# Stick-breaking scores: the causal mask added by VectorE on the way out of the banks, not by products on TensorE

## The chip, the cores and the metric

The kernel runs on one core of one Trainium2 chip. The metric is the device time of one execution in microseconds (us), as the median over runs. Before the change it is 1194.4 us (three runs, 1193.21 to 1194.78).

## The reference, cut to what matters

The program is one sequence of layers over 256 tokens of width 1024: a latent-attention layer with its MLP, a sliding-window layer with its MLP, and a last layer with three branches side by side (an RWKV-7 recurrence, stick-breaking attention, attention to a memory), a gated merge of the three and a convolutional feed-forward. Everything is float32. The change touches only the scores of the stick-breaking attention, eight heads of width 64, in two blocks of 128 queries:

```python
z = jnp.einsum('bhqd,bhkd->bhqk', qb, kb).astype(jnp.float32) * scale
mask = s_idx[None, :] < t_idx[:, None]          # a key strictly before the query
log_1mb = jnp.where(mask, jax.nn.log_sigmoid(-z), 0.0)
log_between = lax.cumsum(log_1mb, axis=3, reverse=True) - log_1mb
attn = jnp.where(mask, jnp.exp(jax.nn.log_sigmoid(z) + log_between), 0.0)
outs.append(jnp.einsum('bhqk,bhkd->bhqd', attn.astype(v.dtype), vb))
```

`q` and `k` are normalised per head first. The kernel gets the mask by adding -1e30 to a score that is not allowed: then its exponential is zero and its softplus is zero.

## The kernel before, in words

**Weights.** 321 slots of 128 x 1024 are streamed once, in order, through a ring of four buffers (`raw`). SyncE loads a slot as soon as VectorE has cut the one that held the buffer. ScalarE makes the high part (`whi`, line 1346), VectorE the low part (`wlo`, line 1882), and TensorE forms each product in three passes (lines 627, 630, 631; with the activations as the stationary side, line 664). Each queue is written out by hand, so every engine runs its instructions in the order of the text, and semaphores order the engines.

**Banks.** Small results go round four PSUM banks (`work`) in the order of the list `RESULTS`: `open_result` waits until the result four places earlier in the list has been drained, `close_result` marks the result as filled, `wait_filled` and `drain` are the reader's side. The four `acc` banks serve the so-called fills: `fill(i)` is one projection of the normed input (8 x 3 passes) that TensorE runs between pieces of the recurrence and of the attention, with its own evacuation `fill_evac(i)` on ScalarE and the cut of a later slot, `fill_cut(i)`, on ScalarE and VectorE.

**Scores.** On TensorE `sbz(c)` (line 1047) makes the scores of the heads 2c and 2c+1, each in a bank of its own. Keys stand on the partitions. Columns 0 to 255 hold keys 0 to 127 against all 256 queries, columns 256 to 383 hold keys 128 to 255 against queries 128 to 255. Into each of the two diagonal squares (columns 0 to 127 and 256 to 383) a product of the identity and the constant `notyet` adds the mask (line 1056). `sbz` opens both banks before its first product. `sbz(0)` runs inside the second half of the recurrence, ahead of `fill(19)` and of the result `("end1", "y")`; `sbz(1)` to `sbz(3)` run one after the other behind the two products `lorag`, and `fill(20)`, the sums `ystat` (line 738), the spreads `memspread` (line 750), `yspread` (line 1219) and `fill(21)` follow.

**Who takes the scores out.** The even heads are taken by ScalarE (lines 1734 and 1735, a copy with a scale per partition), the odd ones by VectorE (lines 2257 and 2258), both into `z8`, scaled by the reciprocal norm of the key. VectorE then forms |z| per head into `e8` (line 2351), ScalarE exp(-|z|) (line 1740) and, in a second run over the heads, ln(1 + that) (line 1762), VectorE the softplus (line 2392). TensorE sums it over the keys (lines 1227 to 1229), VectorE subtracts (line 2418), ScalarE takes the exponential (line 1771), TensorE multiplies by the values (lines 1236 and 1237).

Of the kernel before, what the change touches and what calls it, by code (L numbers as in the profile page):

```python
# [20 lines left out]
ACT = mybir.ActivationFunctionType  # L21
ALU = mybir.AluOpType
AX = mybir.AxisListType

P = 128
T = 256
D = 1024
DC = D // P
NEG = -1.0e30
# [30 lines left out]
for _name, _n in PARAMS:  # L60
# [2 lines left out]


CONSTS = [("ident", 128), ("ones", 1), ("causal", 384), ("cos", 256), ("sin", 256), ("blockones", 128), ("fromhere", 128),
          ("before", 128), ("upto", 128), ("notyet", 128), ("before64", 64), ("ident64", 64), ("level", 6 * 64), ("level0t", 64)]
CCOL = {}
NCON = 0
for _name, _n in CONSTS:
# [4 lines left out]
def constants():  # L74

    i = np.arange(P)
    row, col = i[:, None], i[None, :]
    c = {"ident": np.eye(P), "ones": np.ones((P, 1)), "blockones": (row // 64 == col // 64)}
    c["fromhere"] = row >= col
    c["notyet"] = np.where(row >= col, NEG, 0.0)  # L80
    future = np.where(col > row, NEG, 0.0)
    c["causal"] = np.concatenate([future, np.zeros((P, P)), future], 1)
    half = ROPE // 2
    inv = np.float32(10000.0) ** (-np.arange(half, dtype=np.float32) / np.float32(half))
    ang = (np.arange(T, dtype=np.float32)[None, :] * inv[:, None]).astype(np.float32)
    c["cos"] = np.tile(np.cos(ang), (4, 1))
    c["sin"] = np.tile(np.concatenate([-np.sin(ang), np.sin(ang)], 0), (2, 1))
    c["before"] = row < col
    c["upto"] = row <= col

    row, col = row % 64, col[:, 0:64]
    c["before64"] = row < col
    c["ident64"] = row == col
    levels = []
    for l in range(6):
        b = 1 << l
        levels.append((row // (2 * b) == col // (2 * b)) & (row // b % 2 == 0) & (col // b % 2 == 1))
    c["level"] = np.concatenate(levels, 1)
    c["level0t"] = (row // 2 == col // 2) & (row % 2 == 1) & (col % 2 == 0)

    dist = np.arange(384) - 127
    ok = (dist >= 0) & (dist < 128)
    n = np.maximum(dist, 0)
    nf = np.maximum(n, 1).astype(np.float32)
    large = 16 + (np.log(nf / np.float32(16)) / np.float32(math.log(8)) * np.float32(16)).astype(np.int32)
    bucket = np.where(n < 16, n, np.minimum(large, 31))
    onehot = np.zeros((P, 384))
    onehot[:32] = (bucket[None, :] == np.arange(32)[:, None]) & ok[None, :]
    out = np.zeros((P, NCON), np.float32)
    for name, n_ in CONSTS:  # L110
        out[:, CCOL[name]:CCOL[name] + n_] = c[name]
    band = np.zeros((32, 2, 384), np.float32)
    band[:, 0] = onehot[:32]
    band[:, 1] = np.where(ok, 0.0, NEG)[None, :]
    return out, band
# [161 lines left out]
def build(nc, w, xt, x_tok, ln_rows, memt, consts_in, band_in, params_in, lora_in, gate2_in, relb_in, out):  # L277
    ctx = ExitStack()
    with ctx:
# [34 lines left out]
        hst = stat[:, 3, 0:P].rearrange("p (a b) -> p a b", b=32)  # L314
# [25 lines left out]
        with ExitStack() as second:  # L340
            with ExitStack() as inner:
                tensor(inner, "free_yh", [P, 4, T])
                sbk = tensor(inner, "sbk", [P, 4, T])
                memq = tensor(inner, "memq", [P, 4, T])
                tensor(inner, "free_yl", [P, 4, T])
                sbq = tensor(inner, "sbq", [P, 4, T])
# [29 lines left out]
            with ExitStack() as inner:  # L376
                e8 = tensor(inner, "e8", [P, 8, 384])
                with ExitStack() as innermost:
                    z8 = tensor(innermost, "z8", [P, 8, 384])
# [81 lines left out]
        def C(name, width=P, col=0):  # L461
            return con[:, CCOL[name] + col:CCOL[name] + col + width]
# [36 lines left out]
        HALVES = (LOW, HIGH)  # L499
# [20 lines left out]
        def wait_filled(eng, key, it=None, per=0):  # L520
            n = RESULT[key]
            eng.wait_ge(filled[n % 4], n // 4 + 1 if it is None else it * (per // 4) + (n // 4 + 1))
            return work[n % 4]

        def wait_drained(eng, key, it=None, per=0):
            n = RESULT[key]
            eng.wait_ge(drained[n % 4], n // 4 + 1 if it is None else it * (per // 4) + (n // 4 + 1))

        def drain(ins, key):
            ins.then_inc(drained[RESULT[key] % 4], 1)  # L530
# [76 lines left out]
        def _(pe):  # L607
            mm = nc.tensor.matmul
# [183 lines left out]
            bank = open_result(("mlastat", 0))  # L792
            pe.wait_ge(sig("in_sq"), 5)
            for j in range(5):
                dst = bank[:, 0:T] if j < 3 else bank[:, T:2 * T]
                last = mm(dst, ones, hsq(j), start=j in (0, 3), stop=j in (2, 4))
# [3 lines left out]
            bank = open_result(("ckvt", 0))  # L800
            pe.wait_ge(sig("ckv_ready"), 2)
            for t in range(2):
                for c in range(2):
                    last = nc.tensor.transpose(bank[:, t * T + c * P:t * T + c * P + P], ckv[:, c, half(t)], C("ident"))
            close_result(last, ("ckvt", 0))
            pe.wait_ge(sig("cq_cut"), 1)
            for j in range(16):
                bank = open_result(("q", j))
                for k in range(3):
# [3 lines left out]
                    last = cut_product(bank[:, 0:T], SLOT["q"] + s, tile, cqh[:, k, :], cql[:, k, :], k == 0, k == 2, tile == 0)  # L813
                close_result(last, ("q", j))
            for h in range(MLA_H):
                bank = open_result(("qlat", h))
                wait_drained(pe, ("q", h))
                for c in range(2):
# [3 lines left out]
                    last = cut_product(bank[:, c * T:(c + 1) * T], SLOT["uk"] + s, tile, qnh[:, h, :], qnl[:, h, :], True, True, tile == 0)  # L822
# [13 lines left out]
            for kind, h in pipeline(MLA_STEPS):  # L836
                key = ("mla", (kind, h))
                if kind == "s":
                    bank = open_result(key)
                    wait_drained(pe, ("qlat", h))  # L840
                    off = slice(64 * (h % 2), 64 * (h % 2) + 64)
                    for dst, q, keys in ((bank[:, 0:P], 0, P), (bank[:, P:3 * P], P, T)):
                        for c in range(2):
                            mm(dst, qlat[:, h, c * T + q:c * T + q + P], ckv[:, c, 0:keys], start=c == 0, stop=False)  # L844
                        last = mm(dst, qr[off, h // 2, q:q + P], kr[off, 0:keys], start=False, stop=True)  # L845
# [3 lines left out]
                elif kind == "o":  # L849
                    bank = open_result(key)  # L850
# [5 lines left out]
                else:  # L856
                    bank = open_result(key)
# [62 lines left out]
            for kind, h in SWA_ALL:  # L920
                key = ("swa", (kind, h))
                if kind == "s":
                    chunk_, off = h // 2, slice(64 * (h % 2), 64 * (h % 2) + 64)
                    bank = open_result(key)
# [122 lines left out]
            def sbz(c):  # L1047


                banks = [open_result(("sbz", 2 * c + g)) for g in range(2)]  # L1050
                for keys, queries in ((slice(0, P), slice(0, T)), (slice(P, T), slice(P, T))):
                    first = keys.start + keys.start
                    for bank, off in zip(banks, HALVES):
                        mm(bank[:, first:first + queries.stop - queries.start], sbk[off, c, keys], sbq[off, c, queries], start=True, stop=False)
                    for g, bank in enumerate(banks):
                        last = mm(bank[:, first:first + P], C("ident"), C("notyet"), start=False, stop=True)
                        if keys.start:
                            close_result(last, ("sbz", 2 * c + g))

# [274 lines left out]
        def _(act):  # L1334
# [392 lines left out]
                    fill_evac(10)  # L1727
                    whole(1)

            def sbz(h):  # L1730


                bank = wait_filled(act, ("sbz", h))
                act_fn(z8[:, h, 0:T], bank[:, 0:T], ACT.Copy, scale=hst[:, 0, 16 + h:17 + h])
                drain(act_fn(z8[:, h, T:3 * P], bank[:, T:3 * P], ACT.Copy, scale=hst[:, 0, 24 + h:25 + h]), ("sbz", h))

            def sb_exponential(h):

                act.wait_ge(sig("sb_abs"), h + 1)
                own.link(act_fn(e8[:, h, :], e8[:, h, :], ACT.Exp, scale=-1.0))  # L1740

            sbz(0)
            fill_cut(19)
            for j in range(2):
                bank = wait_filled(act, ("lorag", j))
                drain(act_fn(flat(gg[:, 2 * j:2 * j + 2, :]), bank[:, :], ACT.Copy), ("lorag", j))
            sbz(2)
            wait_drained(act, ("end1", "y"))
            act_fn(sqr[:, 0:4, :], yy[:, :, :], ACT.Square).then_inc(sig("y_sq"), 1)
            for i in (16, 17):  # L1750
                fill_evac(i)
            sbz(4)
            sb_exponential(0)
            sb_exponential(1)
            sbz(6)
            for i in (18, 19):
                fill_evac(i)
            for h in range(2, 8):
# [114 lines left out]
        def _(dve):  # L1873
# [13 lines left out]
            def fill_cut(i):  # L1887

                cuts("sbqk", i)
# [4 lines left out]
            def finish(ins, key):  # L1894

                drain(ins, key)
                wait_drained(dve, key)
# [355 lines left out]

            def sbz(h):

                bank = wait_filled(dve, ("sbz", h))
                ts(z8[:, h, 0:T], bank[:, 0:T], hst[:, 0, 16 + h:17 + h], None, ALU.mult)
                finish(ts(z8[:, h, T:3 * P], bank[:, T:3 * P], hst[:, 0, 24 + h:25 + h], None, ALU.mult), ("sbz", h))

            def inverse_begin(tc):  # L2260

# [24 lines left out]
            for tc in range(2):  # L2286
# [39 lines left out]
                if tc == 0:  # L2326
                    inverse_begin(1)
                    fill_cut(10)
                else:
                    bank = wait_filled(dve, ("memstat2", 0))  # L2330
                    finish(ts(hst[:, 1, 0:16], bank[:, 0:512:32], 1.0 / P, RMS_EPS, ALU.mult, ALU.add), ("memstat2", 0))
                    nc.vector.reciprocal(hst[:, 1, 0:16], hst[:, 1, 0:16]).then_inc(sig("mem_inv2"), 1)
                    fill_cut(17)
                    fill_cut(18)
                    sbz(1)
                key = (f"end{tc}", "y")
                bank = wait_filled(dve, key)
# [8 lines left out]

            def sb_abs(h):

                if h % 2 == 0:
                    wait_drained(dve, ("sbz", h))  # L2350
                stt(e8[:, h, :], z8[:, h, :], -1.0, z8[:, h, :], ALU.mult, ALU.max).then_inc(sig("sb_abs"), 1)

            sb_abs(0)
            sb_abs(1)
            sbz(3)
            fill_cut(19)
            for h in (2, 3):
                sb_abs(h)
            for h in (5, 7):
                sbz(h)  # L2360
            for h in range(4, 8):
                sb_abs(h)
            means, variances, squares = hst[:, 3, 0:16], hst[:, 3, 16:32], stat[:, 3, P:P + 16]
            bank = wait_filled(dve, ("ystat", 0))
            finish(ts(hst[:, 3, :], bank[:, 0:512:16], 1.0 / RW_D, None, ALU.mult), ("ystat", 0))
# [308 lines left out]
```

## Time and profile before

| what | before |
|---|---|
| median of three runs | 1194.4 us |
| the profiled execution's own time | 1190.85 us |
| its span in the trace | 1189.1 us |
| TensorE busy | 1134.3 us, 95% of the span |
| VectorE busy | 777.5 us, 65% |
| ScalarE busy | 648.8 us, 55% |
| chain that ended last | TensorE 86%, VectorE 8%, ScalarE 4% |
| mean granted TensorE clock | 0.984 of full |

All times inside the trace count from the start of the span. The profiled execution ran 3.55 us under the median of the timed runs; sums made from its rows are differences and are carried over to the median. The stretch that the change touches lies between 823 and 843 us, and what depends on the scores goes on until about 897 us.

### The profile page before, as it was taken

The page shows a single profiled execution, that of the slowest core. Times are in us where ns is not written, and L with a number is a line of the kernel's source. Part 1 is how long each engine was busy: PE and PEld are TensorE (multiplying, and loading weights), DVE is VectorE, ACT ScalarE, POOL GpSimd, SP SyncE. Part 2 cuts the span into 40 slices and gives each one's busy share as a digit, 9 for nine tenths or more (in the row PEclk, how much of TensorE's full clock was granted, in tenths as well). Part 3 has the DMA queues.
Part 4 walks back from the last instruction along what each step waited for, and adds up shares of the span by engine and source line. Part 5 has one row for each costly group of instructions (what it writes and reads, how often), then busy time and mean ns, then how long its engine had stood idle before and what let it go on. Part 6 is the DMA issues. An engine that isn't in the chain of part 4 may idle for free.

```text
span 1189.1 us, 23311 instructions
## 1 busy us (share of the span) xinstructions
PE 1134.3 (95%) x8776; PEld 1027.1 (86%) x8776; DVE 777.5 (65%) x1308; ACT 648.8 (55%) x1151; POOL 7.1 (1%) x19
## 2 busy tenths in 40 slices
PE   6999999999999979999997989999989998999998
PEld 6988789999988769999977978899879997999997
DVE  4876475555786676555676765452574686877776
ACT  4545465445567665544547844342736546666664
POOL 1000000000000000000000000000000000000000
PEclk9999999999999999999998999899999999999999
DMA  9350556665665326565562432121114654765663
GB/s 345 113 175 25 189 159 184 188 180 191 191 213 200 107 69 212 185 186 183 188 212 79 152 107 91 46 81 55 54 52 127 209 172 133 213 191 181 191 182 104
DMA packets 49254, 181.76 MB, mean 153 GB/s; under 512 B 5488, under 2 KB 5648, under 8 KB 48416
## 3 DMA queue, kind: packets, MB, share of 16 engines
q1 hardware_dynamic: 46800, 169.37, 45.6%
q0 software_dynamic: 1520, 7.56, 1.9%
q10 hardware_dynamic: 864, 3.84, 0.8%
q8 instruction: 51, 0.84, 0.3%
q14 instruction: 19, 0.16, 0.0%
HBM read 179.68 MB, written 1.07 MB: 152 GB/s over the span
## 4 chain that ended last, share of the span: by engine, by line
PE 86%; DVE 8%; ACT 4%; issue 2%; DMA 1%; DVEq 0%; POOL 0%; ACTq 0%; POOLq 0%
PE acc L664 26%; PE work L627 12%; PE work L630 12%; PE work L631 12%; PE acc L627 3%; PE acc L631 3%; PE acc L630 3%; PE work L1113 2%; DVE wlo L1882 2%; ACT whi L1346 1%; PE work L844 1%; PE work L928 1%; PE work L738 1%; PE work L830 1%; PE work L845 1%
## 5 line engine op out<-in xcount | busy, mean ns | idle before, releaser
L1882 DVE TENSOR_TENSOR wlo<-raw,whi 128x1024 fp32r<-128x1024 f32 x321 | 391.8, 1223 | 180.4 <-ACT whi L1346 179.5
L1346 ACT ACTIVATE whi<-raw 128x1024 fp32r<-128x1024 f32 x321 | 338.0, 1057 | 142.0 <-PE acc L664 89.9
L627 PE MATMUL work<-xh,whi 128*128 128x256 f32 x1112 | 317.2, 285 | 4.5 <-DVE xl L1892 3.8
L630 PE MATMUL work<-xl,whi 128*128 128x256 f32 x1112 | 314.5, 283 | 0.0
L631 PE MATMUL work<-xh,wlo 128*128 128x256 f32 x1112 | 313.7, 282 | 0.0
L627 PEld LDWEIGHTS work<-xh,whi 128*128 128x128 f32 x1112 | 211.8, 190 | 14.4 <-issue 6.4
L630 PEld LDWEIGHTS work<-xl,whi 128*128 128x128 f32 x1112 | 211.6, 190 | 3.1
L631 PEld LDWEIGHTS work<-xh,wlo 128*128 128x128 f32 x1112 | 212.2, 191 | 0.0
L664 PE MATMUL acc<-whi,hl 128*128 128x512 f32 x344 | 107.8, 395 | 0.0
L664 PE MATMUL acc<-whi,hh 128*128 128x512 f32 x344 | 107.7, 394 | 0.0
L664 PE MATMUL acc<-wlo,hh 128*128 128x512 f32 x344 | 107.3, 393 | 0.0
L627 PE MATMUL acc<-xh,whi 128*128 128x256 f32 x288 | 85.4, 297 | 0.0
L631 PE MATMUL acc<-xh,wlo 128*128 128x256 f32 x288 | 81.7, 284 | 0.0
L630 PE MATMUL acc<-xl,whi 128*128 128x256 f32 x288 | 81.6, 283 | 0.0
L1541 ACT ACTIVATE ha<-work 128x256 f32<-128x256 f32 x64 | 24.6, 385 | 101.3 <-PE work L627 94.4
L664 PEld LDWEIGHTS acc<-wlo,hh 128*128 128x128 f32 x344 | 64.6, 188 | 15.3
L664 PEld LDWEIGHTS acc<-whi,hl 128*128 128x128 f32 x344 | 64.6, 188 | 15.0
L664 PEld LDWEIGHTS acc<-whi,hh 128*128 128x128 f32 x344 | 59.3, 188 | 8.4
L2120 DVE TENSOR_TENSOR hb<-ha 128x256 f32<-128x256 f32 x64 | 27.2, 426 | 45.3 <-ACT ha L1541 45.3
L627 PEld LDWEIGHTS acc<-xh,whi 128*128 128x128 f32 x288 | 55.4, 192 | 1.6 <-issue 0.7
L630 PEld LDWEIGHTS acc<-xl,whi 128*128 128x128 f32 x288 | 55.3, 192 | 0.7 <-issue 0.5
L631 PEld LDWEIGHTS acc<-xh,wlo 128*128 128x128 f32 x288 | 55.2, 192 | 0.0
(430 smaller groups left out, 1724.4 us busy)
## 6 DMA issues: line engine op xcount, KB each, us to landing
raw<-weights SPq DMA_DIRECT2D x321, 512.0 KB, 3.6
gb<-ln_rows POOLq DMA_DIRECT2D x4, 1024.0 KB, 6.6
bias<-bias_scratch POOLq DMA_DIRECT2D x1, 2048.0 KB, 12.1
qlat<-mem_t ACTq DMA_DIRECT2D x1, 1024.0 KB, 15.3
x<-x_tok ACTq DMA_DIRECT2D x1, 1024.0 KB, 18.4
out_tok<-res SPq DMA_DIRECT2D x4, 256.0 KB, 2.1
sqr<-x_t ACTq DMA_DIRECT2D x1, 768.0 KB, 9.4
con<-table POOLq DMA_DIRECT2D x1, 608.0 KB, 4.1
```

Of the source, the lines that this page charges most:

```text
L627: a = mm(dst, whi[:, n % RING, col], hi, start=start, stop=False, skip_group_check=shared)
L630: mm(dst, whi[:, n % RING, col], lo, start=False, stop=False, skip_group_check=shared)
L631: return mm(dst, wlo[:, n % RING, col], hi, start=False, stop=stop, skip_group_check=shared)
L664: ins = mm(acc[2 * t + d][:, :], left[:, half(t)], right[:, n % RING, d * 512:d * 512 + 512], start=first and a == 0, stop=last and a == 2)
L738: last = mm(dst, src[:, half(t)], one.broadcast_to([P, heads, width // heads]), start=True, stop=True)
L830: last = nc.tensor.transpose(bank[:, b * P:b * P + P], probability_buffer(stage, h)[:, a * P:a * P + P], C("ident"))
L844: mm(dst, qlat[:, h, c * T + q:c * T + q + P], ckv[:, c, 0:keys], start=c == 0, stop=False)
L1113: last = mm(bank[off, (2 * j + k) * 64:(2 * j + k) * 64 + 64], left, right, start=True, stop=True)
L1346: act_fn(whi[:, n % RING, :], raw[:, n % RING, :], ACT.Copy).then_inc(cut_hi, 1)
L1541: act_fn(ha[:, f % 2, :], bank[:, 0:T], ACT.Relu).then_inc(sig("relu"), 1)
L1882: tt(wlo[:, n % RING, :], raw[:, n % RING, :], whi[:, n % RING, :].bitcast(F32), ALU.subtract).then_inc(cut_lo, 1)
L2120: tt(hb[:, f % 2, :], ha[:, f % 2, :], ha[:, f % 2, :], ALU.mult).then_inc(sig("h_squared"), 1)
```

## The change

The products of identity and mask leave TensorE. The constant becomes 256 columns wide, the strict triangle and a square of zeros, so that one instruction can add it over the first 256 columns of a bank. VectorE takes all eight heads out, with two `scalar_tensor_tensor` instructions per head (bank times scale plus mask), and ScalarE none. VectorE's order after the recurrence is two heads out, then |z| of both, three times over.

```diff
-          ("before", 128), ("upto", 128), ("notyet", 128), ...
+          ("before", 128), ("upto", 128), ("notyet", 256), ...
-    c["notyet"] = np.where(row >= col, NEG, 0.0)
+    c["notyet"] = np.concatenate([np.where(row >= col, NEG, 0.0), np.zeros((P, P))], 1)
 # TensorE, sbz(c)
-                    for bank, off in zip(banks, HALVES):
-                        mm(bank[:, first:first + queries.stop - queries.start], sbk[off, c, keys], sbq[off, c, queries], start=True, stop=False)
-                    for g, bank in enumerate(banks):
-                        last = mm(bank[:, first:first + P], C("ident"), C("notyet"), start=False, stop=True)
+                    for g, (bank, off) in enumerate(zip(banks, HALVES)):
+                        last = mm(bank[:, first:first + queries.stop - queries.start], sbk[off, c, keys], sbq[off, c, queries], start=True, stop=True)
                         if keys.start:
                             close_result(last, ("sbz", 2 * c + g))
 # ScalarE
-            def sbz(h):
-                bank = wait_filled(act, ("sbz", h))
-                act_fn(z8[:, h, 0:T], bank[:, 0:T], ACT.Copy, scale=hst[:, 0, 16 + h:17 + h])
-                drain(act_fn(z8[:, h, T:3 * P], bank[:, T:3 * P], ACT.Copy, scale=hst[:, 0, 24 + h:25 + h]), ("sbz", h))
...
-            sbz(0)
             fill_cut(19)
...
-            sbz(2)
...
-            sbz(4)
             sb_exponential(0)
             sb_exponential(1)
-            sbz(6)
 # VectorE
             def sbz(h):
                 bank = wait_filled(dve, ("sbz", h))
-                ts(z8[:, h, 0:T], bank[:, 0:T], hst[:, 0, 16 + h:17 + h], None, ALU.mult)
-                finish(ts(z8[:, h, T:3 * P], bank[:, T:3 * P], hst[:, 0, 24 + h:25 + h], None, ALU.mult), ("sbz", h))
+                stt(z8[:, h, 0:T], bank[:, 0:T], hst[:, 0, 16 + h:17 + h], C("notyet", T), ALU.mult, ALU.add)
+                finish(stt(z8[:, h, T:3 * P], bank[:, T:3 * P], hst[:, 0, 24 + h:25 + h], C("notyet"), ALU.mult, ALU.add), ("sbz", h))
...
+                    sbz(0)
                     sbz(1)
...
             def sb_abs(h):
-                if h % 2 == 0:
-                    wait_drained(dve, ("sbz", h))
...
             sb_abs(0)
             sb_abs(1)
-            sbz(3)
             fill_cut(19)
-            for h in (2, 3):
-                sb_abs(h)
-            for h in (5, 7):
-                sbz(h)
-            for h in range(4, 8):
-                sb_abs(h)
+            for c in range(1, 4):
+                for h in (2 * c, 2 * c + 1):
+                    sbz(h)
+                for h in (2 * c, 2 * c + 1):
+                    sb_abs(h)
```

## Rows read from the trace of the kernel before

**Rows 1.** The page: busy time per engine, and the last chain by engine.
```profile
PE 1134.3 (95%) x8776; PEld 1027.1 (86%) x8776; DVE 777.5 (65%) x1308; ACT 648.8 (55%) x1151; POOL 7.1 (1%) x19
...
PE 86%; DVE 8%; ACT 4%; issue 2%; DMA 1%; DVEq 0%; POOL 0%; ACTq 0%; POOLq 0%
```

**Rows 2.** The chain in order: start us, length us, engine, tile, line.
```profile
834.94 0.63 PE work L1054 x4
835.57 0.64 PE work L1056 x4
836.21 0.42 PE work L1054 x4
836.63 0.64 PE work L1056 x4
...
841.95 0.12 PE acc L627
...
844.77 3.49 PE work L738 x32
848.26 3.38 PE work L750 x16
```

**Rows 3.** Instructions of line 1056: durations ns min/median/max, first and last start.
```profile
L1056 PE MATMUL work<-con x32: 275/275/377, 824.6 to 841.7; 128*128 128x128 f32 x32
```

**Rows 4.** VectorE in order of time, 833 to 840 us: start, length, instruction.
```profile
833.86 1.03 DVE L2351 SCALAR_TENSOR_TENSOR e<-z 128x384 f32<-128x384 f32 x2
837.31 0.48 DVE L2257 TENSOR_SCALAR z<-work,stat 128x256 f32<-128x256 f32 x1 [2.43 <-PE work L1056]
837.72 0.34 DVE L2258 TENSOR_SCALAR z<-work,stat 128x128 f32<-128x128 f32 x1
838.09 1.23 DVE L1882 TENSOR_TENSOR wlo<-raw,whi 128x1024 fp32r<-128x1024 f32 x1
```

**Rows 5.** VectorE's groups by line and shape, 780 to 900 us: busy us, mean ns.
```profile
L2351 DVE SCALAR_TENSOR_TENSOR e<-z 128x384 f32<-128x384 f32 x8 | 4.0, 552 | 0.1
L2374 DVE SCALAR_TENSOR_TENSOR km<-km,par,work 128x512 f32<-128x512 f32 x2 | 1.5, 742 | 0.6 <-PE work L750 0.6
L2382 DVE SCALAR_TENSOR_TENSOR v_<-work,v_ 128x512 f32<-128x512 f32 x2 | 1.4, 690 | 0.4 <-PE work L1219 0.4
```

**Rows 6.** ScalarE in order of time, 834 to 855 us.
```profile
834.98 0.60 ACT L1746 ACTIVATE kk<-work 128x512 f32<-128x512 f32 x1 [0.27 <-PE work L962]
843.74 3.32 ACT L1740 ACTIVATE e<-e 128x384 f32<-128x384 f32 x6
847.10 1.06 ACT L1346 ACTIVATE whi<-raw 128x1024 fp32r<-128x1024 f32 x1
849.47 3.41 ACT L1762 ACTIVATE e<-e 128x384 f32<-128x384 f32 x8
853.97 1.06 ACT L1346 ACTIVATE whi<-raw 128x1024 fp32r<-128x1024 f32 x1 [1.09 <-PE acc L627]
```

**Rows 7.** The chain in order, at 865 us.
```profile
864.86 0.56 DVE z L2418
```

**Rows 8.** SyncE's waits, 820 us to the end: us in total, times, longest.
```profile
SPq L556 <- DVE wlo L1882: 283.2, 100, 19.9
```

**Rows 9.** Page: DMA issues of weights and constants, KB each, median us to landing.
```profile
raw<-weights SPq DMA_DIRECT2D x321, 512.0 KB, 3.6
...
con<-table POOLq DMA_DIRECT2D x1, 608.0 KB, 4.1
```

**Rows 10.** Stretches: length, busy per engine, granted clock (PEclk), DMA share, GB/s.
```profile
817.70:820.80 3.10, 3.10 (x17) 3.10 (x16) 2.53 (x3) 1.17 (x2) 0.00 (x0) 0.50 0.16 36
848.30:851.30 3.00, 3.00 (x16) 3.00 (x16) 2.70 (x7) 2.99 (x6) 0.00 (x0) 0.51 0.00 0
```

**Rows 11.** The chain in order, just ahead of and inside the first stretch of rows 10.
```profile
817.32 0.11 PE work L738
...
818.38 0.21 PE acc L631
```

More of the change, by code:

```diff
@@ L65 @@
 CONSTS = [("ident", 128), ("ones", 1), ("causal", 384), ("cos", 256), ("sin", 256), ("blockones", 128), ("fromhere", 128),
-          ("before", 128), ("upto", 128), ("notyet", 128), ("before64", 64), ("ident64", 64), ("level", 6 * 64), ("level0t", 64)]
+          ("before", 128), ("upto", 128), ("notyet", 256), ("before64", 64), ("ident64", 64), ("level", 6 * 64), ("level0t", 64)]
 CCOL = {}
```

## The prediction

> **What bounds the kernel now.** I read the page's busy times first and its last chain second [rows 1]: TensorE works 95% of the span and makes 86% of the chain, so time comes off the kernel where TensorE has less to do and is not made to wait. Next comes the chain in order around the scores [rows 2]. From 834.94 to 841.95 us it is TensorE without a gap: per pair of heads 0.63 us of score products, 0.64 us of mask products, 0.42 and 0.64 us again, 2.33 us a pair. Then come fill(20), the 32 sums (3.49 us), the 16 spreads (3.38 us). Nobody else is on the path there. After fill(21) the chain changes: at 864.86 us it goes over to VectorE's subtraction and ScalarE's exponential [rows 7]. So two questions decide: how much TensorE loses, and whether VectorE and ScalarE can bring their part forward by as much.
>
> **Part 1, mask products removed.** Line 1056 has 32 matmul instructions [rows 3], in groups of four, so 8 groups, two in each of the four pairs. A group holds the chain for 0.64 us [rows 2]: 8 x 0.64 = 5.12 us off the path, 1.28 us a pair. The score products of a pair then stand back to back, which this trace does not show. I take 0.63 + 0.42 = 1.05 us a pair. Bounds: both groups at 0.42 or both at 0.63, so 0.84 us less or more over the four pairs.
>
> **Part 2, all heads on VectorE.** Two instructions a head before, 0.48 and 0.34 us, with 0.41 us from start to start and 0.37 us from the second to the next instruction [rows 4]: 0.78 us a head. The new form is a scalar_tensor_tensor out of a bank with a scale per partition. Its nearest row is line 2374, 742 ns for 512 columns; lines 2382 and 2351 give the slope, (690 - 552) / 128 = 1.08 ns a column [rows 5], so an estimate of 742 - 256 x 1.08 = 466 ns and 742 - 384 x 1.08 = 327 ns. That is within 4% of the instructions that it replaces, and I keep 0.78 us. Bounds: 0.02 us less by this estimate, and above, neither can cost more than 552 ns, the price of 384 columns, so 1.10 us a head.
>
> **Part 3, the wait that this makes.** sbz(3) needs the two banks that sbz(1) filled, with heads 2 and 3. Before, ScalarE and VectorE emptied them side by side; now one engine does both. Worked through in the chain's time, everything 1.28 us earlier after sbz(0):
> - TensorE starts sbz(1) at 834.94 - 1.28 = 833.66 and ends it at 834.71. sbz(2) needs ScalarE's second gate copy, 834.98 + 0.60 - 1.28 = 834.30 [rows 6]: no wait, end 835.76.
> - VectorE: |z| of heads 0 and 1 from 833.86 - 1.28 = 832.58 for 1.03, then the cut of fill_cut(19), which now stands ahead of the heads, for 1.23 [rows 4]: free at 834.84. Two heads at 0.78: banks free at 836.40.
> - TensorE waits 836.40 - 835.76 = 0.64 us, sbz(3) ends at 837.45 instead of 841.95. Gain there 4.50 us.
>
> Queued on VectorE behind this: |z| until 837.43, heads 4 and 5 until 838.99, |z| until 840.02, heads 6 and 7 until 841.58, |z| until 842.61. TensorE's queue behind sbz(3): fill(20) (2.82 us in rows 2) ends at 840.27, and the sums need head 4's bank (838.2), the spreads from 843.76 on heads 5 and 6, the next result head 7's (841.58). None is late; the nearest has 2 us to spare, so this is the only new wait.
>
> **Part 4, ScalarE.** It loses eight instructions and gains none. Its last exp(-|z|) waits for the last |z|: 842.61 + 3.32 / 6 = 843.16. From the cut at 847.10 to the first logarithm are 2.37 us, the eight logarithms take 3.41 us [rows 6]: done at 848.94. What stands behind them waited for TensorE's fill(21) and started at 853.97; 4.5 us earlier is 849.47. So the chain of |z|, exponential and logarithm keeps 0.53 us of slack: the cover is thin, and each 0.1 us more a head moves its end 0.6 us.
>
> **Part 5, the rest.** The sbz(0) that VectorE takes over falls in its wait for the recurrence. The wider constant adds 64 KB to a transfer of 608 KB in 4.1 us [rows 9], some 0.4 us beside TensorE's work hundreds of microseconds earlier: nothing. If it did sit on the path it would cost those 0.4 us. SyncE waits 283 us for VectorE's cuts in the rest of the kernel and a slot lands in 3.6 us [rows 8, 9]: loads follow the engines, so a shift passes through to the end.
>
> **Sum.** 5.12 - 0.64 = 4.5 us. Against the profiled execution: 1190.85 - 4.5 = 1186.35. That execution lies 3.55 us below the median of the runs; the forecast for the median is 1194.4 - 4.5 = 1189.9 us.
>
> **The rivals.**
> - *The clock falls once more.* Behind the 32 small sums ahead of 817.4 us, and behind those that end at 848.26, the granted clock is 0.50 and 0.51 (1.2 GHz instead of 2.4) for some 3 us [rows 10]; a fill's product then takes 0.21 us in the chain against 0.12 [rows 11, 2]. The scores become a thinner stretch with a wait in it, ahead of fill(20). A fall there costs 3.1 / 0.21 x 0.09 = 1.3 us: gain 3.2, 1191.2. Two falls (a second on fill(21)): gain 1.9, 1192.5, within 0.2%. For it: the place is thinner than before. Against: 0.64 us of waiting is short, and both falls seen here stand behind some 3.5 us of small sums. The Trainium skill (TensorE: Matmul & The Clock Gate, A second HAM failure mode: psum-queue depth-cycling) describes this: short idling between groups of matmuls, from going round the banks, makes the clock swing.
> - *A fall goes away.* The one at 848.3 may land elsewhere or not at all. The spreads would take 0.16 us each as the mask products did instead of 3.38 / 16 = 0.21: 0.8 us more, gain 5.3, 1189.1.
> - *The mask's read halves VectorE's rate.* Line 2351, with both tensor sources in SBUF, takes 552 ns for 384 columns, and line 2382, with one in a bank, keeps to 1.08 ns a column [rows 5]: nothing is halved there. If the added mask did it, a head would cost 0.78 + 384 x 1.08 ns = 1.19 us, the logarithms would end at 848.94 + 6 x 0.41 = 851.4, and the gain would be 853.97 - 851.4 = 2.6 us: 1191.8. The Trainium skill (Vector Engine (DVE) Microarchitecture Reference, Points that are easy to get wrong) says that this form of instruction halves its throughput with two SBUF sources that are not bf16. By that rule line 2351 would be slow, and this trace does not agree (552 ns).
> - *The gain is given back.* From 864.86 us the chain is on VectorE and ScalarE [rows 7]. If their part did not start earlier, TensorE would wait there for as long as it had gained: 1194.4. For it, the thin cover in part 4. Against, what they do there starts from TensorE's results, 4.5 us earlier as well.
> - *VectorE becomes the bound: slower.* One mechanism: the price of a head, h. The logarithms end at 848.94 + 6 (h - 0.78) and pass the old 853.97 at h = 1.62 us; from there on ScalarE's exponentials are later than before, and so is the chain of rows 7. At h = 2.1 it is 2.9 us late: 1197.3. Nothing in rows 5 comes near this: even 512 columns take 742 ns.
>
> **How the numbers follow.** This kernel's measurement can tell about 0.2%, 2.4 us, from no change. Chances: forecast 0.51; halved rate 0.03; clock falls once 0.15, twice 0.05; a fall goes away 0.11; given back 0.11; slower 0.04. Faster: 0.51 + 0.03 + 0.15 + 0.11 = 0.80; same: 0.05 + 0.11 = 0.16; slower 0.04. The range: below, no wait and score groups at their lower bound and a fall gone, 5.12 + 0.84 + 0.8 = 6.8, 1187.6, widened to 1187.4 for the spread of runs; above, two falls, 1192.5, which also takes in 1.10 us a head (logarithms 1.9 us later, at 850.9, so a gain of 3.1 us). What lies outside is the gain given back in full and the slower case, 0.15.
>
> **What would show it.** Line 1056 is gone and four pairs of line 1054 take about 1.05 us each. A wait of TensorE of 0.5 to 0.8 us ahead of the last pair, ended by VectorE's take-out of the heads. VectorE's take-outs at about 0.47 and 0.33 us. The last logarithm ends about 4 us earlier, ScalarE still waits for TensorE in the cut behind it, and fill(20), the sums and the hand-over at 864.86 are each some 4.5 us earlier. The forecast is wrong if a head costs over 1.1 us, if a second gap of TensorE appears ahead of the sums, or if the stretch until 897 us grows by what the scores save.

## The result: 0.46% faster, and the time outside the stated range

The changed kernel takes 1185.83 us (median of 13 runs, 1183.11 to 1188.67), the kernel before in the same comparison 1191.45 us (13 runs, 1188.41 to 1194.93). The ratio is 0.9954, with an interval from 0.9939 to 0.9969, so 3.7 to 7.3 us faster. Forecast were 4.5 us less and 1189.9 us, with a range from 1187.4 to 1192.6. The difference holds, the time does not: it lies 1.6 us below the range. One run of the kernel before, of 103 timed in all, ran at a mean clock of 0.557 and took 1841.16 us; it is left out of every figure below.

The page of the changed kernel, busy times and last chain (compare rows 1):

```profile
PE 1128.3 (95%) x8744; PEld 1023.4 (86%) x8744; DVE 780.3 (66%) x1316; ACT 645.7 (54%) x1143; POOL 7.1 (1%) x19
...
PE 85%; DVE 8%; ACT 4%; issue 2%; DMA 1%; DVEq 0%; POOL 0%; ACTq 0%; POOLq 0%
```

TensorE has exactly 32 matmuls fewer and 6.0 us less to do, VectorE eight instructions and 2.8 us more. (TensorE's busy time also moves with the clock, from 1126.5 to 1131.8 us among three traces of the changed kernel; the count is the surer of the two.) The chain in order through the scores, where rows 2 had TensorE without a gap (start, length, engine, tile, line; line 1054 is still the score products, 2245 and 2246 are the take-outs, 2338 is |z|):

```profile
824.27 0.85 PE work L1054 x8
825.13 0.32 PE acc L627
...
832.07 0.70 DVE v_ L2327
832.77 0.02 issue
832.79 1.03 DVE e L2338 x2
833.82 1.01 DVE wlo L1869
834.83 0.04 issue
834.87 0.48 DVE z L2245
835.35 0.27 DVE z L2246
835.62 0.03 issue
835.64 0.48 DVE z L2245
836.13 0.27 DVE z L2246
836.40 0.14 issue
836.53 0.92 PE work L1054 x8
837.46 0.32 PE acc L627
...
840.47 3.49 PE work L738 x32
843.96 1.87 PE work L750 x16
```

For four microseconds the chain now runs over VectorE: |z| of heads 0 and 1, the cut, heads 2 and 3, and only then TensorE's fourth pair. TensorE's own rows show the gap itself, ahead of that pair, in brackets with its releaser:

```profile
833.81 1.77 PE L1054 MATMUL work<-sbq,sbk 64*128 64x256 f32 x16
836.53 0.92 PE L1054 MATMUL work<-sbq,sbk 64*128 64x256 f32 x8 [0.95 <-DVE z L2246]
```

Starts of the pieces that follow, in us from the first score product of the same trace, so that whatever lies ahead of it drops out (each is a difference of two starts):

| piece | before | before again | changed | changed again | third |
|---|---|---|---|---|---|
| 32 sums | 20.66 | 20.63 | 16.10 | 16.10 | 16.10 |
| 16 spreads | 24.15 | 24.62 | 19.58 | 19.59 | 19.59 |
| first softplus sums | 32.25 | 33.82 | 26.02 | 26.02 | 26.02 |
| first product of the values | 40.80 | 42.33 | 34.53 | 34.53 | 34.53 |
| first scores of the memory | 54.66 | 56.19 | 48.38 | 48.40 | 48.43 |

Up to the sums the change is worth 20.66 - 16.10 = 4.56 us, and between 4.53 and 4.56 us in every pair of these traces. Behind them the first trace of before has a stretch at half clock, and the changed kernel's first trace has none:

```profile
843.96:845.80 1.84, 1.84 (x17) 1.84 (x17) 1.67 (x6) 1.81 (x3) 0.00 (x0) 1.00 0.05 9
991.50:995.00 3.50, 3.50 (x21) 3.50 (x20) 2.65 (x8) 3.27 (x9) 0.00 (x0) 0.59 0.00 0
```

(stretch, length, busy times, then the granted clock: the first line is the spreads, at 1.00 where rows 10 have 0.51.) The second line is a stretch that did run at full clock before: a fall at 991.5 us, behind a wait of TensorE of 3.2 us for the normalisation that follows the merge. So when the spreads are done the changed kernel is 6.0 us ahead in these two traces, at the end of the span 3.2 us, counted from the first score product in both, and neither is what the change does.

### The profile page after: what moved, and what is told of

It reads as the page before. It is cut to its first block, busy times and chain, and to the rows that moved or that the text cites. A ratio compares the mean times of both kernels' runs of the same rounds, so it can differ in the third digit from the quotient of the medians.

```text
span 1186.1 us, 23247 instructions
## 1 busy us (share of the span) xinstructions
PE 1128.3 (95%) x8744; PEld 1023.4 (86%) x8744; DVE 780.3 (66%) x1316; ACT 645.7 (54%) x1143; POOL 7.1 (1%) x19
## 3 DMA queue, kind: packets, MB, share of 16 engines
HBM read 179.74 MB, written 1.07 MB: 152 GB/s over the span
## 4 chain that ended last, share of the span: by engine, by line
PE 85%; DVE 8%; ACT 4%; issue 2%; DMA 1%; DVEq 0%; POOL 0%; ACTq 0%; POOLq 0%
PE acc L664 26%; PE work L627 12%; PE work L630 12%; PE work L631 12%; PE acc L627 3%; PE acc L630 3%; PE acc L631 3%; PE work L1111 2%; DVE wlo L1869 2%; ACT whi L1344 1%; PE work L844 1%; PE work L928 1%; PE work L738 1%; PE work L830 1%; PE work L845 1%
## 5 line engine op out<-in xcount | busy, mean ns | idle before, releaser
L1344 ACT ACTIVATE whi<-raw 128x1024 fp32r<-128x1024 f32 x321 | 337.9, 1056 | 141.6 <-PE acc L664 90.1
```

The source lines that it names most:

```text
L1344: act_fn(whi[:, n % RING, :], raw[:, n % RING, :], ACT.Copy).then_inc(cut_hi, 1)
```

## The experiments

Every one was timed against the kernel before on the same chip. The timed ratios are good to 0.2%, 2 us, to either side; so terms of half a microsecond are read from the traces, where the distance between two pieces repeats to 0.05 us at equal clock.

**1. The kernel before, once more** (no edit).

> The kernel before, unchanged, profiled once more beside the others. Theory 1 (path): the change is worth what TensorE loses in the scores, and nothing else that differs between two executions comes from it. Then this run repeats the first trace up to the granted clock: ratio 1.000, the stretch from the first score product to the hand-over at the end of the sums the same within 0.3 us wherever the clock is the same. Theory 2 (clock): the executions differ among themselves by 3 us and more because the stretches at 0.5 fall in other places; this trace then shows the fall behind the sums (3.38 us of spreads at 848 us in the first trace) moved or gone, with a spread's time of 1.9 us where it is gone. Rival: the spread between executions lies at the start or the end of the span (transfers); then the stretches between are the same to 0.3 us.

Ratio 1.000 (0.9979 to 1.0021). The way to the sums is 20.63 us against 20.66, and the first product of the values comes at 42.33 instead of 40.80: the two executions differ in where the clock falls and for how long. The time at the lower clock is 38 us in the first trace of before, 44 in this one, and 35 to 50 in all twelve. At half speed, 6 to 7 us more cost up to 3.5 us. The runs say the same more broadly: over the 89 runs of the kernel before in the comparisons of the experiments, time and mean granted clock go together with a correlation of -0.96.

**2. The changed kernel, once more and a third time** (no edit).

> The changed kernel once more. Path: ratio to before 0.9955 to 0.9965 (4.2 to 5.4 us), with a gap of TensorE of 0.95 us ahead of the fourth pair of heads, and four pairs of score products at 0.85 us. Clock: the place of the falls differs from the first trace of the changed kernel, above all the one at 991 us behind the last wait of the merge; the mean ratio stays at what the path gives, and a single comparison can be 1.5 us off per fall. Given back later: the ratio is above 0.998.

> The changed kernel a third time. Path: ratio 0.996 (4.56 us) within its interval; the two sets before gave 0.9954 and 0.9944. If the change also took falls away for good, 0.995 or less again and full clock over sums and spreads in this trace too (1.87 us for the spreads); if that was chance, a fall may stand there (3.3 us). The wait for the last output is 1.8 or 3.3 us, as in all traces so far.

Ratios 0.9944 (0.9924 to 0.9964) and 0.9971 (0.9954 to 0.9988), together with the first 0.9954. The table above shows these traces equal to 0.05 us up to the memory's scores. All three had a fall near 991 us (990 to 999 us); of the two traces of before one had it and one had not. Sums and spreads ran at full clock in all three; whether that is the change or chance is taken up below. The end of the span differs as well: SyncE's wait for the last output is 1.8 us in some traces (both of before among them) and 3.3 us in others, of one and the same kernel. First the changed kernel's first trace, then its third:

```profile
SPq L279 <- DMA out_tok<-res: 3.3, 1, 3.3
```

```profile
SPq L279 <- DMA out_tok<-res: 1.8, 1, 1.8
```

All runs of all comparisons together, each change against its like: the kernel before 1191.66 us on average (102 runs), the changed kernel 1186.68 us (36 runs), a difference of 5.0 us with an uncertainty of 0.9 us (twice the standard error). The 4.56 us of the traces lie within it.

**3. The mask products left out, nothing else.**

```diff
 # sbz(c) of the kernel before; ScalarE and VectorE take the heads out as before
-                    for bank, off in zip(banks, HALVES):
-                        mm(..., sbk[off, c, keys], sbq[off, c, queries], start=True, stop=False)
-                    for g, bank in enumerate(banks):
-                        last = mm(bank[:, first:first + P], C("ident"), C("notyet"), start=False, stop=True)
+                    for g, (bank, off) in enumerate(zip(banks, HALVES)):
+                        last = mm(..., sbk[off, c, keys], sbq[off, c, queries], start=True, stop=True)
```

> Only the mask products are left out; ScalarE and VectorE share the heads as before. Left out of the computation: the causal mask of the stick-breaking scores. Path: TensorE's stretch of scores is four times 0.85 us instead of 2.33, and with two engines emptying the banks there is no gap ahead of the fourth pair: 5.9 us, ratio 0.9950, some 0.9 us better than the changed kernel. If the gap of the changed kernel is hidden anyway: equal to the changed kernel. Given back later: above 0.998.

Ratio 0.9965 (0.9946 to 0.9984), not the 0.9950 expected. The gap ahead of the fourth pair shrinks from 0.95 to 0.11 us, and the sums start at 15.48 us. So the products are worth 20.66 - 15.48 = 5.18 us, not 5.9: the sum of the prediction had 5.12, and my expectation here had it wrong.

The 5.18 us are not made up as the sum had it. Pairs that follow each other start 0.85 us apart, not 1.05. Only the two pairs with a fill behind them come to 1.05 us, since the fill's first product takes 0.32 us in the chain above instead of the 0.12 that it took behind a mask product [rows 2]. Against that stand two short waits that the kernel before did not have. The fourth pair starts 1.04 us after the third, 0.19 us late, and fill(20) starts 1.07 us after the fourth pair, 0.22 us late. TensorE's weight loads show the two waits. The first is for the take-outs of heads 2 and 3, where ScalarE's is done 0.06 us before VectorE's; the second is for ScalarE's `gates`:

```profile
835.51 0.76 PEld L1054 LDWEIGHTS work<-sbq,sbk 64*128 64x128 f32 x8 [0.28 <-ACT z L1733]
836.62 0.19 PEld L627 LDWEIGHTS acc<-xh,whi 128*128 128x128 f32 x1 [0.34 <-ACT gates L1381]
```

Without these 0.41 us the products would be worth 5.6 us, an estimate.

What was not expected is behind the sums. The first softplus sums start at 26.28 us, 0.26 us later than in the changed kernel, though the sums start 0.62 us earlier. TensorE, ScalarE and VectorE of this kernel:

```profile
833.66 2.81 PE L1054 MATMUL work<-sbq,sbk 64*128 64x256 f32 x24
...
850.34 0.67 PE L1225 MATMUL work<-sqr,con 128*128 128x256 f32 x2 [0.71 <-DVE sqr L2390]
...
844.39 1.06 ACT L1344 ACTIVATE whi<-raw 128x1024 fp32r<-128x1024 f32 x1
...
846.76 3.42 ACT L1760 ACTIVATE e<-e 128x384 f32<-128x384 f32 x8
...
845.48 1.23 DVE L1880 TENSOR_TENSOR wlo<-raw,whi 128x1024 fp32r<-128x1024 f32 x1 [1.14 <-ACT whi L1344]
```

ScalarE, which still takes four heads out between its exponentials, makes the high part of the next slot late; VectorE waits for it 1.14 us, everything in VectorE's queue behind is late, and TensorE waits 0.71 us for the softplus. The values start at 34.86 us, 0.33 us behind the changed kernel. With the products gone, ScalarE's chain is the next bound.

**4. The heads moved, the mask products kept.**

```diff
 # VectorE, all eight heads, in the order of the changed kernel; sbz(c) of TensorE as before
-                stt(z8[:, h, 0:T], bank[:, 0:T], hst[:, 0, 16 + h:17 + h], C("notyet", T), ALU.mult, ALU.add)
+                ts(z8[:, h, 0:T], bank[:, 0:T], hst[:, 0, 16 + h:17 + h], None, ALU.mult)
...
```

> The mask products stay on TensorE; VectorE takes all eight heads out, in the order of the changed kernel. Path: TensorE's pairs stay 2.33 us long, and the two heads that VectorE empties in 1.56 us are free before the fourth pair begins, so no gap; from the first score product to the sums 20.6 us as before, ratio 0.999 to 1.001. Theory B (the move is worth something by itself, because ScalarE's exponentials and VectorE's cut of fill_cut(20) behind them come earlier): the logarithms end some 1.4 us earlier than before, but here nothing waits for that, so again 1.000. If the move costs: a gap of TensorE ahead of the fourth pair and a ratio above 1.000.

Ratio 0.9997 (0.9979 to 1.0014), 20.69 us to the sums. By itself the move changes nothing that the runs can tell: the logarithms end 1.7 us earlier than before (27.24 us against 28.93 from the first score product), but nothing waits for them. The wider constant is in this kernel too; its 0.4 us at most is too small for the runs to show. This trace is also the kernel before at full clock from the sums on: spreads at 24.18, softplus sums at 30.58, values at 39.09, memory's scores at 52.96. Against it the changed kernel is ahead by 4.59, 4.60, 4.56, 4.56 and 4.58 us from the sums to the memory. The gain arises in the scores and is handed on whole, over VectorE's and ScalarE's part as well.

**5. Heads moved, no mask at all.**

```diff
 # the changed kernel, VectorE's sbz(h)
-                stt(z8[:, h, 0:T], bank[:, 0:T], hst[:, 0, 16 + h:17 + h], C("notyet", T), ALU.mult, ALU.add)
+                ts(z8[:, h, 0:T], bank[:, 0:T], hst[:, 0, 16 + h:17 + h], None, ALU.mult)
...
```

> The changed kernel with the multiply alone where the multiply and add stand; left out of the computation: the causal mask of the stick-breaking scores. If the add costs nothing on VectorE (theory 1): instructions of 0.48 and 0.34 us as in the changed kernel, the same gap of 0.95 us, first score product to the sums 16.1 us, first product of the values at 34.5 us where the clock is full. Beside the run that only leaves the products out (18.97 us to the spreads, 34.86 us to the values) it shows what moving the heads alone does: theory B says 0.3 to 0.9 us better behind the spreads. If the second operand halves VectorE's rate, this kernel is 1.5 to 2 us faster than the changed one.

Ratio 0.9955 (0.9938 to 0.9972); 16.13 us to the sums, 26.02 to the softplus sums, 34.53 to the values, as in the changed kernel. Adding the mask costs VectorE nothing. VectorE's groups in the changed kernel say the same (busy us, mean ns), beside 0.48 and 0.34 us for the multiply alone [rows 4]:

```profile
L2338 DVE SCALAR_TENSOR_TENSOR e<-z 128x384 f32<-128x384 f32 x8 | 4.1, 554 | 0.1
L2245 DVE SCALAR_TENSOR_TENSOR z<-work,stat,con 128x256 f32<-128x256 f32 x8 | 3.8, 481 | 4.7 <-PE work L1054 4.5
L2246 DVE SCALAR_TENSOR_TENSOR z<-work,stat,con 128x128 f32<-128x128 f32 x8 | 2.7, 342 | 0.0
```

Beside experiment 3 it isolates the move: 0.65 us are lost at the sums (the gap), 0.91 us won between sums and softplus sums (16.13 to 26.02, against 15.48 to 26.28). So the move pays for its own gap, once the products are gone, and not before.

**6. Each take-out of heads 2 to 7 twice.**

```diff
 # the changed kernel, VectorE's sbz(h)
+                if h >= 2:
+                    stt(e8[:, h, 0:T], bank[:, 0:T], hst[:, 0, 16 + h:17 + h], C("notyet", T), ALU.mult, ALU.add)
+                    stt(e8[:, h, T:3 * P], bank[:, T:3 * P], hst[:, 0, 24 + h:25 + h], C("notyet"), ALU.mult, ALU.add)
                 stt(z8[:, h, 0:T], bank[:, 0:T], hst[:, 0, 16 + h:17 + h], C("notyet", T), ALU.mult, ALU.add)
```

> The changed kernel with each take-out of the heads 2 to 7 done twice, first into a tile that is overwritten: a head costs 1.55 us instead of 0.78. Path, by the sum of the prediction: the gap ahead of the fourth pair grows by 1.55 us to 2.5 us, the sums start 17.7 us after the first score product, and the logarithms end 6 x 0.78 = 4.7 us later, which is 4 us behind the end of the slack; the first product of the values comes about 38.5 us after the first score product at full clock, against 34.5 and 40.8 us before with a fall in it. Ratio to before 0.999 to 1.000, the edge of the slower case. Rival (VectorE's time in this stretch is hidden): not over 36 us, ratio 0.996.

Ratio 0.9966 (0.9948 to 0.9984). A head cost 1.43 us (834.27 to 835.70 below) and not 1.55, and the logarithms ended 28.7 us after the first score product instead of 24.7: 6 x 0.65 = 3.9, the slope of the prediction. VectorE, ScalarE, the chain and the clock of this kernel:

```profile
834.27 0.48 DVE L2246 SCALAR_TENSOR_TENSOR e<-work,stat,con 128x256 f32<-128x256 f32 x1
...
834.93 0.47 DVE L2248 SCALAR_TENSOR_TENSOR z<-work,stat,con 128x256 f32<-128x256 f32 x1
...
835.70 0.48 DVE L2246 SCALAR_TENSOR_TENSOR e<-work,stat,con 128x256 f32<-128x256 f32 x1
...
848.84 3.42 ACT L1749 ACTIVATE e<-e 128x384 f32<-128x384 f32 x8
...
837.24 1.65 PE work L1054 x8
...
837.30:844.00 6.70, 6.70 (x34) 6.36 (x34) 6.59 (x19) 3.14 (x7) 0.00 (x0) 0.52 0.01 2
```

Expected were 17.7 us to the sums; measured, 20.37. The clock put 3.0 us on, and the cheaper head took some 0.3 us off: behind the longer gap the fourth pair (1.65 us in the chain instead of 0.92) and fill(20) (5.2 us instead of 3.0) ran at 0.52. That is the rival of the falling clock, seen once: here TensorE stood still for some 2.2 us ahead of it, in the changed kernel for 0.95 us and without a fall there in any of three traces. One trace does not show that the gap is the cause. So the time at the softplus sums, 31.92 us, is late by the gap and by the clock (a second fall stood over the spreads) and not by the logarithms; ScalarE waited 0.77 us for TensorE behind them. The hidden-work rival (under 36 us to the values) falls with 40.43, but a clean test of the point at which ScalarE's chain decides it is not.

**7. Fills in the middle of the sums.**

```diff
 # the changed kernel, TensorE: the memory's sums, and those behind the scores
+                        if c == 3:
+                            fill(18)
                     close_result(last, ("memstat2", 0))
-                    fill(18)
...
-            fill(20)
...
                     last = token_sums(bank, 8 * a + c, 16, src[:, c, :], 2)
+                if a == 0:
+                    fill(20)
```

> The changed kernel with fill(18) put in the middle of the memory's 32 sums and fill(20) in the middle of the 32 sums behind the scores. Clock: the falls that follow those two stretches of 3.5 us of small work (0.5 at 818 and at 848 us in the first trace of before) need them unbroken; with a fill in between neither comes, in this trace and in most runs, worth 0.8 to 1.5 us each where it was there: ratio to before 0.993 against 0.9955 of the changed kernel, and a narrower spread of the runs. Rival (the falls do not care for the order): falls near 818 or 848 us as often as before, ratio as the changed kernel. Either way the gap of 0.95 us stays, since fill(20) still comes behind the fourth pair.

Ratio 0.9952 (0.9934 to 0.9971), runs from 1181.84 to 1192.09, a spread no narrower, and not the 0.993 expected. Falls came all the same (stretch, length, busy, clock):

```profile
840.20:843.40 3.20, 3.20 (x19) 3.20 (x18) 1.85 (x5) 2.20 (x5) 0.00 (x0) 0.57 0.00 0
804.30:810.80 6.50, 6.50 (x40) 5.76 (x40) 1.40 (x3) 1.27 (x2) 0.00 (x0) 0.67 0.00 0
```

The theory that a fall needs the unbroken 3.5 us of small sums is gone: with a fill in the middle the clock fell at 840 us all the same. What does bring a fall about stays open. The edit is no clean test of the order alone, since the sums, now straight behind the fourth pair, wait for VectorE to empty head 4's bank:

```profile
837.84 1.97 PE L738 MATMUL work<-con,v_ 128*128 128x32 f32 x16 [0.70 <-DVE z L2248]
```

**8. fill(20) ahead of the fourth pair**, timed twice.

```diff
 # the changed kernel, TensorE
-            for c in range(1, 4):
+            for c in range(1, 3):
                 sbz(c)
             fill(20)
+            sbz(3)
```

> The changed kernel with fill(20) ahead of the fourth pair of heads instead of behind it. Path: the 0.95 us gap ahead of that pair is gone, as its banks come free during the fill; the sums need the bank of head 4 only, and the result that needs head 7's comes 5 us behind: 0.9 us less than the changed kernel, ratio to before 0.9947, and no new gap over 0.1 us until fill(21). Rival (the wait moves): VectorE gets heads 6 and 7 as late as before, ScalarE's logarithms end no earlier and the path is held up at the softplus: equal to the changed kernel.

> The version with fill(20) ahead of the fourth pair once more, beside the changed kernel on the same chip. Path: first score product to the sums 15.5 us, and median 0.6 us under the changed kernel's, ratio to before 0.9950; the interval is some 0.2% wide to either side, so 0.6 us can only be seen in the sum of both sets of runs, if at all. Rival (fewer gaps on TensorE, fewer falls): more than 1.5 us under the changed kernel. Its first profile had a fall over the sums and one over the spreads; if that comes from the new order it is there again, if it comes from where the execution happens to stand it need not be.

Ratios 0.9950 (0.9930 to 0.9969) and 0.9949 (0.9930 to 0.9967). The first trace had a fall over sums and spreads, the second none. Of the second, TensorE in order of time:

```profile
837.15 1.78 PE L1054 MATMUL work<-sbq,sbk 64*128 64x256 f32 x16
839.13 0.39 PE L627 MATMUL acc<-xh,whi 128*128 128x256 f32 x1 [0.20 <-ACT gates L1382]
...
842.18 0.92 PE L1054 MATMUL work<-sbq,sbk 64*128 64x256 f32 x8
843.03 1.97 PE L738 MATMUL work<-con,v_ 128*128 128x32 f32 x16
```

No bracket stands ahead of the last pair: the fill hides VectorE's two heads. But the fill itself now waits 0.20 us for ScalarE, against the expectation of no new gap over 0.1 us. Sums at 15.48 us instead of 16.10, softplus sums at 25.47 instead of 26.02, values at 33.98 instead of 34.53, memory's scores at 47.85 instead of 48.4. So the order gains 0.62 us at the sums, and 0.55 us of it reach the memory. I had expected 0.9. The traces account for the rest. In the changed kernel the fourth pair starts 1.88 us after the third, 1.03 us more than the 0.85 of pairs in a row. Without that gap 0.41 us come up elsewhere, 1.03 - 0.41 = 0.62: in experiment 3 the two short waits named there, here a start of fill(20) that is 0.28 us late behind the third pair, and 0.13 us more from the fill's first product to what follows it. In the changed kernel the wait for `gates` lies hidden in the gap. In the runs (24 against 36) the averages are 1185.51 and 1186.68 us, 1.2 us apart with an uncertainty of 1.2; what carries the reading is the traces. By them it is the best version of all, 4.56 + 0.55 = 5.1 us better than before.

## Why the prediction was right in the difference and wrong in the time

- **What bounds the kernel.** Held. TensorE was the path, and what left it in the scores came out at the end of the stretch unchanged.
- **Part 1, 5.12 us for the products.** Held as a number, 5.18 us (experiment 3), and not in its terms. 1.05 us a pair is right only ahead of a fill; the two pairs with another pair behind them take 0.85 us, the lower bound. That would make the products worth 5.6 us, and two short waits of 0.41 us together, which the prediction did not have, bring it back. That the two nearly cancel is luck.
- **Part 2, 0.78 us a head.** Held: 481 and 342 ns, 0.77 us from head to head. Line 2338, with two SBUF sources, takes 554 ns for 384 columns, and the added mask nothing (experiment 5); the halving that the Trainium skill (Vector Engine (DVE) Microarchitecture Reference, Points that are easy to get wrong) states for two such sources is not there, and the measurement decides.
- **Part 3, one new wait of 0.64 us.** The place and the instruction that ends it held; the size did not. The wait itself is 0.95 us, above the 0.5 to 0.8 us that the prediction named as its sign. In the prediction's time (0.26 us earlier than this trace) the third pair ended at 835.32 us and not at 835.76, since two pairs cost 0.85 us and not 1.05, and the banks were free at 836.14 and not at 836.40, since the cut of fill_cut(19) held VectorE 1.01 us in the chain and not 1.23; from the last take-out to TensorE's start come another 0.14 us. The net 0.62 us of experiments 3 and 8 agree with 0.64 for another reason, the 0.41 us that come up where the gap is gone. The sum is robust against the price of a pair all the same: TensorE's fourth pair starts when VectorE has emptied the banks, so what sbz(1) and sbz(2) cost less only lengthens the wait.
- **Part 4, ScalarE's cover.** Held for the cost, and narrowly; the sign that the prediction gave for it, ScalarE still waiting for TensorE in the cut behind the logarithms, did not come. Rows 6 had the cut behind the logarithms wait for TensorE; here is ScalarE in the changed kernel:

```profile
842.06 1.08 ACT L1731 ACTIVATE e<-e 128x384 f32<-128x384 f32 x2 [0.89 <-DVE e L2338]
843.17 1.06 ACT L1344 ACTIVATE whi<-raw 128x1024 fp32r<-128x1024 f32 x1
...
845.53 3.42 ACT L1749 ACTIVATE e<-e 128x384 f32<-128x384 f32 x8
848.86 1.05 ACT L1344 ACTIVATE whi<-raw 128x1024 fp32r<-128x1024 f32 x1
```

  The logarithms end at 848.95 (forecast 848.94; this trace runs 0.26 us later throughout), and the cut follows without a wait: in this trace the spreads ran at full clock, TensorE came 1.5 us earlier than reckoned and the 0.53 us of slack are used up. That the move off ScalarE is itself needed for this, 0.9 us, was not seen; I had costed it as neutral.
- **Part 5.** Held: at the memory's scores the lead is 4.58 us, as at the sums, and the 5.0 us of the runs say that it reaches the end. The wider constant was not tested alone.
- **Where it failed: the last step, from the difference to the time.** The sum carried 4.5 us over to 1194.4 us, the median of three runs, and widened the range by 0.2 us for the spread of runs. The kernel before has a median of 1191.45 us in the 13 runs of the comparison, and its 102 runs in all reach from 1187.4 to 1195.95 us. The three that were shown lay near the upper end, while the profiled execution, 3.55 us lower at 1190.85 us, lay near the middle; that was written down and not used. Of the miss of 1189.9 - 1185.83 = 4.1 us, 1194.4 - 1191.45 = 2.95 us are the base, and the remaining 1.1 us lie within the ratio's interval. With the 13 runs as base the same sum gives 1186.95 us.
- **The rivals.** *The clock falls once more* was half right: it is what moves single executions, in both kernels, and it came behind a gap of some 2.2 us (experiment 6). At the changed kernel's own gap it did not come. *A fall goes away* describes the first pair of traces, but the kernel before also ran there at full clock (experiment 4). *Given back* and *halved rate* fell with the table. *Slower* had the right slope, and a head's price stayed far from it.

Whether the changed kernel has fewer falls on average is not shown. Three of its traces and one of experiment 5 are at full clock over sums and spreads, two of three with the products in place are not, but the orders of experiments 7 and 8 had falls there too. By the granted clocks of the runs the kernel before spends 40.8 us at the lower clock (89 runs) and the changed kernel 39.0 (36 runs), 1.8 us apart with an uncertainty of 2.0. The 5.0 us of the runs against 4.56 of the traces is within the uncertainty and needs no such effect.

## What to carry to other kernels

Work taken off the engine that sets the path is worth its time in the chain, minus the wait that the other engines' new load makes; for that, walk the queue of the engine that takes over, instruction by instruction, as far as the bank that the first engine needs next. Then ask whether the move pays elsewhere: here the add was free, the gap cost 0.62 us, and freeing ScalarE gave 0.9 us back. A sum can come out right with wrong terms: compare each wait and each length with the trace, and not only the total. A difference worked out to half a microsecond says nothing on the absolute time where executions of one program differ by 8 us: take the base from many runs, or widen the range by its spread, and use the profiled execution as one more run.

## What the runs showed of the hardware

The granted clock of this single-core program falls to 0.50 for 3.4 to 10.2 us at a time. One fall of 10.2 us, from about 625 us on, stands in all twelve traces; most others change their places. The time at the lower clock was 35 to 50 us in the twelve traced executions. The wait for the last output was 1.8 us in eight of them and 3.3 us in four. A multiply and add with a mask from SBUF out of a bank takes VectorE 481 ns for 256 columns, the multiply alone 484. Score products of 64 rows in two halves follow each other at 0.85 us a pair, and the full-height product behind them comes 0.2 us later than after another full-height one (0.32 against 0.12 us in the chain).
